# Regrouping the tiles of a one-core encoder layer: two tiles in the first weight pass, the sample alone in the last, with the first weights loaded into the gather ring

## The chip, the cores and the metric

The kernel runs on one core of a Trainium2 chip. The metric is the device time of one execution in microseconds (us), lower is better. Engines are named as the profile names them: PE (TensorE), DVE (VectorE), ACT (ScalarE), POOL (GpSimd) and SP (SyncE, which here only issues DMAs).

## The reference, cut to what matters

One layer of a streaming encoder over 1024 prompt frames and 32 sample frames, width 1024, float32:

```
h = RMSNorm(x) * g_norm1;   z = h @ w_in                  # 1024 x 3096
x = x + concat[GLA(z_gla), FoX(z_fox)] @ w_out            # gated linear attention, forgetting attention
h2 = RMSNorm(x) * g_norm2
q = h2 @ w_q                                              # 8 heads of 256
s = q . subkeys; top 16 of 128 twice, top 16 of the 256 sums -> 16 experts per head and their softmax g
x = x + sum over the 128 experts of  g * gelu(u[idx] . h2) * v[idx]
```

Each of the 128 experts of a frame is a row of 1024 values of `u` and one of `v`, fetched by index from a table of 16384 rows. Attention is causal over the prompt; the sample's 32 frames see 1024 cached keys and themselves.

## The kernel before

**Tiles.** There are 9 tiles of 128 rows: tiles 0 to 7 are the prompt, tile 8 is the sample, repeated in 4 copies that share its experts between them (32 fetches in place of 128). Tiles are grouped in `BATCHES`, here [0], [1, 2], [3, 4], [5, 6], [7, 8]. All tiles of a batch use each weight chunk while it is in SBUF. A batch takes 24 chunks (`CHUNKS`): 12 of `w_in` and 4 of `w_out` (1 MB each), 8 of `w_q` with its subkeys (1.125 MB each). They go through two buffers, `wb` (`WBUF = 2`): the chunk after next is loaded only when the matmuls of the chunk in its buffer are done.

**Front.** This is all that leads to the expert indices: for a batch, `mix_front` (norm of x, 12 chunks times the tiles of the batch of projection units, gates and their cumulative sums), `gla` tile by tile, `attend` tile by tile, `project` (4 chunks times tiles, then the second norm), and `route`: for each head and tile a unit of key scores on PE and two rounds of top 16 on DVE. The functions are generators; every engine runs its own version of each, step by step.

**Back.** There are 1056 slots (`NS`; 128 for each prompt tile, 32 for the sample). In a slot POOL issues one indirect DMA (line 734) that brings a row of u and a row of v for each of 128 frames, 1 MB, into one of 8 places of `ring`; DVE multiplies u with h2 and sums (line 1662); ACT applies gelu and scales the identity by it (lines 995 to 1002); PE adds the v rows into PSUM by a matmul with that diagonal (line 1301), or DVE adds them itself (line 1676, as `on_vector` says). A place of the ring is free for the gather 8 slots on when its v row is added. POOL waits for `routed`, which counts the finished units, at the first slot of each head.

**Order.** `front_plan` gives each front step a worth in rough microseconds (a projection unit 2.1, a GLA step 1.36, a routing step 0.37, ...) and each unit of routing a due slot, and from that the number of front steps each engine runs before the first slot (`PROLOGUE`) and up to each slot (`UPTO`):

```
for _ in range(PROLOGUE):
    next(front)
f = PROLOGUE
for s in range(NS + DRAIN):
    next(back)
    while f < (UPTO[s] if s < NS else FRONT):
        next(front)
        f += 1
```

So every engine's instruction stream is front steps woven into slots, in a fixed order. Batch b + 1 must be routed before the slots of its first tile begin.

**The norm of x.** For the first norm, `xT` (the rows transposed, chunks of 128 features on the partitions) is loaded from `dram["xT"]`, and the plain rows are loaded a second time from `dram["xr"]` into `mix` by `rows()`. ACT squares `mix` with an accumulating sum (line 767) and takes the root (769), DVE takes the reciprocal (1365). DVE multiplies `xT` with g_norm1 (1361), PE projects the 24 small columns (1039) and then the chunks (1072).

**Constants.** ACT's queue issues 23 small loads before its first activation, among them `ident`, `tri`, `less`, `fold`, `iota`, the cache's gates, the sample's GLA state and `g2`. PE and DVE wait for the first 11 (`EARLY`) before the gates.

## Time and profile before

| | |
|---|---|
| median of 3 runs | 3257.18 us (3256.09 to 3258.45) |
| profiled execution, its own time | 3259.53 us |
| its span, first to last instruction | 3257.7 us |
| mean granted TensorE clock | 0.907 |
| busy: PE / DVE / ACT / POOL | 82% / 78% / 46% / 40% |
| moved by DMA | 1269.82 MB, 390 GB/s over the span |
| of it in the gathers' queue | 1107.36 MB |

### The profile page before, as it was taken

What the parts mean: (1) busy time and instruction counts of PE and PEld (TensorE: products, weight loads), DVE (VectorE), ACT (ScalarE), POOL (GpSimd) and SP (SyncE); (2) the same over time, 40 slices, a digit from 0 to 9 for tenths busy, and PEclk for the clock granted to TensorE, in tenths of its full rate; (3) what the DMA queues carried; (4) which work ended last, traced back from release to release, by engine and by line L of the source; (5) the groups of instructions that cost most, each with busy time, mean ns of one, the idle gap of its engine ahead of it and who ended that gap; (6) DMA issues with size and microseconds to landing.
All of it is one profiled execution on the core that took longest, in us unless ns stands there. A gap on an engine that the chain in (4) does not pass through costs nothing. (4 is left out here: it accounts for less than half of the span.)

```text
span 3257.7 us, 34318 instructions
## 1 busy us (share of the span) xinstructions
PE 2673.6 (82%) x9396; PEld 1587.3 (49%) x9396; DVE 2528.8 (78%) x5522; ACT 1489.3 (46%) x3922; POOL 1290.6 (40%) x1062
## 2 busy tenths in 40 slices
PE   7768788886987888787977898888887898888777
PEld 5647456443753455444643455444643446444322
DVE  2498887999668768997677777998668766888864
ACT  2252463454235744454245654444245663444532
POOL 0024333443344434334443443444444434444443
PEclk9789758998998999998988899998998999988889
DMA  6499988999999999999999899999999999999998
GB/s 219 153 410 398 375 328 340 421 421 404 398 421 398 420 395 395 418 415 394 421 417 374 354 407 410 415 421 404 422 418 380 415 369 406 416 420 418 408 421 352
DMA packets 193753, 1269.82 MB, mean 390 GB/s; under 512 B 23720, under 2 KB 36792, under 8 KB 43032
## 3 DMA queue, kind: packets, MB, share of 16 engines
q0 software_dynamic: 152064, 1107.36, 83.4%
q1 hardware_dynamic: 36712, 154.26, 11.9%
q10 hardware_dynamic: 4784, 6.01, 0.6%
q8 instruction: 75, 1.23, 0.2%
q14 instruction: 118, 0.97, 0.1%
HBM read 1258.55 MB, written 9.00 MB: 389 GB/s over the span
## 5 line engine op out<-in xcount | busy, mean ns | idle before, releaser
L734 POOL DMA_INDIRECT uv_ring<-in_peer_uv,expert_index x1056 | 1285.8, 1218 | 1944.3 <-PE ps_acc L1301 1491.6
L1301 PE MATMUL ps_acc<-uv_ring,coef_diag 128*128 128x512 f32 x2744 | 1455.7, 672 | 451.1 <-ACT coef_diag L1000 430.5
L1662 DVE CUSTOM_DVE_ANT_0 uv_ring<-uv_ring,h_rows 128x1024 f32<-128x1024 f32 x1056 | 1281.7, 1220 | 357.5 <-DMA uv_ring<-in_peer_uv,expert_index 347.9
L1301 PEld LDWEIGHTS ps_acc<-uv_ring,coef_diag 128*128 128x128 f32 x2744 | 552.1, 212 | 1113.3 <-ACT coef_diag L1000 569.5
L995 ACT ACTIVATE gelu_u_dot_h<-u_dot_h 128x2 f32<-128x2 f32 x528 | 107.2, 203 | 1370.0 <-DVE u_dot_h L1662 1363.5
L1676 DVE SCALAR_TENSOR_TENSOR v_sums<-uv_ring,coefficients,v_sums 128x1024 f32<-128x1024 f32 x362 | 464.3, 1283 | 47.5 <-ACT coefficients L1002 42.9
L1072 PE MATMUL ps_scores<-weight_chunk,rows_T 128*128 128x256 f32 x1728 | 395.3, 384 | 18.8 <-DMA weight_chunk<-in_w_in_chunks 18.7
L1072 PEld LDWEIGHTS ps_scores<-weight_chunk,rows_T 128*128 128x128 f32 x1728 | 329.1, 192 | 98.9 <-issue 32.7
L1259 PE MATMUL ps_turn<-rows_T,weight_chunk 128*128 128x256 f32 (+1 forms) x1280 | 265.6, 362 | 2.7 <-ACT rows_T L902 2.6
L1000 ACT ACTIVATE coef_diag<-coef_diag,gelu_u_dot_h 128x128 f32<-128x128 f32 x686 | 254.8, 397 | 16.6
L1259 PEld LDWEIGHTS ps_turn<-rows_T,weight_chunk 128*128 128x128 f32 x1280 | 226.8, 194 | 54.5 <-issue 30.8
L992 ACT ACTIVATE coef_diag<-ident,expert_weight 128x128 f32<-128x128 f32 x654 | 237.5, 388 | 0.4
L995 ACT ACT_TABLE_LOAD x175 | 224.5, 1283 | 12.0 <-DVE u_dot_h L1662 8.7
L1228 PE MATMUL ps_scores<-weight_chunk,rows_T 128*128 128x256 f32 x576 | 133.8, 391 | 4.6 <-DMA weight_chunk<-in_w_out_chunks 3.9
L1137 PE MATMUL ps_scores<-k_pairs_T,mixing_or_attention 64*128 64x512 f32 (+4 forms) x240 | 124.8, 605 | 14.3 <-ACT mixing_or_attention L862 9.7
L1228 PEld LDWEIGHTS ps_scores<-weight_chunk,rows_T 128*128 128x128 f32 x576 | 113.0, 197 | 30.8 <-issue 8.8
L1511 DVE TENSOR_REDUCE neg_max<-ps_scores 128x1 f32<-128x128 f32 (+8 forms) x72 | 58.3, 811 | 86.1 <-PE ps_scores L1140 86.1
L1154 PEld LDWEIGHTS ps_out<-v_rows,mixing_or_attention 128*128 128x128 f32 x720 | 100.9, 212 | 30.2 <-issue 24.2
L1154 PE MATMUL ps_out<-v_rows,mixing_or_attention 128*128 128x64 f32 x720 | 101.1, 290 | 5.2 <-ACT mixing_or_attention L872 4.5
L1002 ACT ACTIVATE coefficients<-gelu_u_dot_h,expert_weight 128x1 f32<-128x1 f32 x370 | 100.8, 280 | 1.0
L957 ACT ACT_TABLE_LOAD x71 | 91.1, 1283 | 1.3
L1662 DVE DVE_READ_ACCUMULATOR2_ANT u_dot_h<- 128x1 f32 x1056 | 87.7, 83 | 0.0
(190 smaller groups left out, 2175.8 us busy)
## 6 DMA issues: line engine op xcount, KB each, us to landing
weight_chunk<-in_w_in_chunks SPq DMA_DIRECT2D x60, 1024.0 KB
weight_chunk<-in_w_peer_q_and_subkeys SPq DMA_DIRECT2D x40, 1152.0 KB
weight_chunk<-in_w_out_chunks SPq DMA_DIRECT2D x20, 1024.0 KB
uv_ring<-in_peer_uv,expert_index POOLq DMA_INDIRECT x1056
rows_T<-in_x_T SPq DMA_DIRECT2D x9, 512.0 KB, 44.0
mix_rows<-in_x_rows SPq DMA_DIRECT2D x9, 512.0 KB
x_mid<-in_x_rows SPq DMA_DIRECT2D x9, 512.0 KB, 13.6
out_y_p<-v_sums ACTq DMA_DIRECT2D x8, 512.0 KB
```

Source lines behind the costliest of these rows:

```text
L734: pool.indirect_dma_start(out=ring[:, s % RING, :], out_offset=None, in_=dram["uv"], in_offset=bass.IndirectOffsetOnAxis(ap=idx[:, t % IDX ...
L992: act.activation(diag[:, (GRP * g + n) % RING, :], matrix[:], ACT.Copy, scale=gw[:, t % IDX, i + n:i + n + 1]).then_inc(dgw, 1)
L995: act.activation(gel[:, g % 2, :], dots[:, g % 2, :], ACT.Gelu).then_inc(geld, 1)
L1000: act.activation(diag[:, r, :], diag[:, r, :], ACT.Copy, scale=gel[:, g % 2, n:n + 1]).then_inc(dgd, 1)
L1072: mm = pe.matmul(S[:, lo:lo + CW], xT[i][:, k, :], wb[chunk % WBUF][:, k * CW:(k + 1) * CW], start=(k == 0), stop=(k == KD - 1), skip_grou ...
L1137: pe.matmul(S[:, lo + x:lo + y], fqT[a:a + FD, pair, :], kT[a:a + FD, pair, x:y], start=True, stop=False)
L1154: mm = pe.matmul(O[:, h, :], pT[k % 2][0:blocks[n], n - 4 * q, :], v[0:blocks[n], n, h * FD:(h + 1) * FD], start=(n == 0), stop=(n == len( ...
L1228: mm = pe.matmul(S[:, 512 * (step % 3):512 * (step % 3) + CW], xT[i][:, k, :], wb[chunk % WBUF][:, k * CW:(k + 1) * CW], start=(k == 0), s ...
L1259: mm = pe.matmul(pq_ps[q % 2][:, c, 0:n * P], wb[chunk % WBUF][:, k * CW + c * DKEY:k * CW + (c + 1) * DKEY], xT_all[:, k, 0:n, :], start= ...
L1301: mm = pe.matmul(acc[:, c, :], diag[:, r, :], ring[:, r, D + c * 512:D + (c + 1) * 512], start=first, stop=False, skip_group_check=True)
L1662: dve.tensor_tensor_reduce(out=ring[:, s % RING, 0:D], in0=ring[:, s % RING, 0:D], in1=h2[:], scale=1.0, scalar=0.0, op0=ALU.mult, op1=ALU ...
L1676: dve.scalar_tensor_tensor(out=sums[:, b, :], in0=ring[:, (GRP * g + x) % RING, D:], scalar=coef[:, g % 2, x:x + 1], in1=so_far, op0=ALU.m ...
```

## The change

It does these things:

- `BATCHES` becomes [0, 1], [2, 3], [4, 5], [6, 7], [8]. There are 5 batches and 120 chunk loads as before. `front_plan` is not edited, but works from the new list.
- The first 8 chunks of the program are loaded into the 8 places of `ring` (empty until the first gather), the next 2 into `wb`, the 6 after them (the last 2 of `w_in` and the 4 of `w_out`) into places 0 to 5 of the ring again. From chunk 16 on the two buffers `wb` take turns as before. `weights(n)` tells the place, the semaphore and the count.
- `ident`, `tri`, `fold`, `less` and `iota` are views of one tensor `consts` that one DMA loads. ACT's queue issues 9 loads; PE and DVE wait for 5 of them before the gates, and DVE for the 4 others (`gla_in`) before GLA. The cache's gates, `earlier`, `identb`, `causal`, `head`, `g2` and the sample's state are loaded on SP's queue after chunk 9.
- The plain rows are not loaded into `mix` any more. ACT squares `xT` into `mix` without a sum, and PE sums the squares over the features by 8 matmuls a tile with a column of ones (`ss_ps`). DVE multiplies `xT` by g_norm1 only after the square (`x_sq`). Root and reciprocal move from the first steps to step n + 2 of `mix_front`.
- The cumulative sums over the cache's gates (`past`, `past_sums`, `past_gates`, `past_split`) come later, partly in tile 0's GLA.

```diff
-BATCHES = [[0], [1, 2], [3, 4], [5, 6], [7, 8]]
+BATCHES = [[0, 1], [2, 3], [4, 5], [6, 7], [8]]
...
+RING_END = IN_CH + OUT_CH
...
+    consts = sb("packed_consts", [P, 4 * P + 2 + TOPK])
+    ident, fold = consts[:, 0:P], consts[:, 3 * P:4 * P]
+    tri = consts[:, P:3 * P].rearrange("p (a t) -> p a t", a=2)
+    less = consts[0:NC_ROWS, 4 * P:4 * P + 2]
+    iota = consts[:, 4 * P + 2:]
+    ones = tri[:, 0, P - 1:P]
...
+    ss_ps = [O_flat[:, 2 * P + i:2 * P + i + 1] for i in range(NB)]
...
+    def weights(n):
+
+        if n < RING:
+            return ring[:, n, :], first_in[n], 16
+        if RING + WBUF <= n < RING_END:
+            r = n - RING - WBUF
+            return ring[:, r, :], first_in[r], 32
+        m = n - RING if n < RING_END else n - RING_END + WBUF
+        return wb[m % WBUF][:], wb_in[m % WBUF], 16 * (m // WBUF + 1)
+
+    EARLY, GLA_IN, LATE = 5, 4, 4
...
         def chunk(bi, c):
             n = CHUNKS * bi + c
-            b = n % WBUF
-            if n >= WBUF:
-                bu, cu = divmod(n - WBUF, CHUNKS)
+            to, here, _ = weights(n)
+            last = None
+            if n >= RING_END + WBUF:
+                last = n - WBUF
+            elif n >= RING_END:
+                last = n - RING_END + RING
+            elif n >= RING + WBUF:
+                last = n - RING - WBUF
+            if last is not None:
+                bu, cu = divmod(last, CHUNKS)
                 tiles = len(BATCHES[bu])
                 if cu < IN_CH:
                     sp.wait_ge(z_mm, IN_CH * tiles_before(bu) + (cu + 1) * tiles)
                 else:
                     sp.wait_ge(s_mm, units_before(bu) + (cu - IN_CH - OUT_CH + 1) * tiles)
             if c < IN_CH:
-                sp.dma_start(wb[b][:, 0:KD * CW], dram["w_in_chunks"][c]).then_inc(wb_in[b], 16)
+                sp.dma_start(to[:, 0:KD * CW], dram["w_in_chunks"][c]).then_inc(here, 16)
             elif c < IN_CH + OUT_CH:
-                sp.dma_start(wb[b][:, 0:KD * CW], dram["w_out"][c - IN_CH]).then_inc(wb_in[b], 16)
+                sp.dma_start(to[:, 0:KD * CW], dram["w_out"][c - IN_CH]).then_inc(here, 16)
             else:
-                sp.dma_start(wb[b][:], dram["w_q"][c - IN_CH - OUT_CH]).then_inc(wb_in[b], 16)
+                sp.dma_start(to, dram["w_q"][c - IN_CH - OUT_CH]).then_inc(here, 16)
...
-        def rows(bi, ts):
-            if bi:
-                sp.wait_ge(q_t, fills_before(ts[0]))
-            for i, t in enumerate(ts):
-                sp.dma_start(mix[i][:], dram["xr"][t]).then_inc(xr_in[i], 16)
+        def constants():
+            sp.dma_start(pastf.rearrange("p (n h) -> p n h", h=FH),
+                         io["cache_fox_logf"][0, 0].rearrange("(n p) h -> p n h", p=P)).then_inc(past_in, 16)
+            sp.dma_start(earlier, dram["earlier"]).then_inc(past_in, 16)
+            for dst, src in ((identb[:], dram["ident_b"]), (causal[:], dram["causal"]), (head[:], dram["head"]),
+                             (g2[:], io["g_norm2"].to_broadcast([P, D]))):
+                sp.dma_start(dst, src).then_inc(late_in, 16)
+            for h in range(GH):
+                sp.dma_start(S_gla[1][rows_of(h), h // 2, :], io["state_gla"][h]).then_inc(s_ld, 16)
...
-                rows(bi, ts)
             else:
                 chunk(bi, 0)
                 turned_rows(bi, ts)
             for c in range(1, IN_CH):
+                if bi == 0 and c == RING + WBUF:
+                    constants()
                 chunk(bi, c)
-            for c in range(IN_CH, IN_CH + WBUF):
+            ahead = (OUT_CH if bi == 0 else 0) + WBUF
+            for c in range(IN_CH, IN_CH + ahead):
                 chunk(bi, c)
...
-            for c in range(IN_CH + WBUF, IN_CH + OUT_CH + WBUF):
+            for c in range(IN_CH + ahead, CHUNKS):
                 chunk(bi, c)
-            for c in range(IN_CH + OUT_CH + WBUF, CHUNKS):
-                chunk(bi, c)
-                if c == CHUNKS - 3 and bi + 1 < len(BATCHES):
-                    rows(bi + 1, BATCHES[bi + 1])
...
-        for dst, src in ((ident[:], dram["ident"]),
-                         (ba[:, 0:GATES], io["b_gla_a"].to_broadcast([P, GATES])), (ba[:, GATES:], io["b_fox_f"].to_broadcast([P, FH])),
-                         (tri[:], dram["tri"]), (masks[:], dram["masks"]), (less[:], dram["less"]),
-                         (gon[:], io["g_gla_onorm"].to_broadcast([P, GV])),
-                         (gqk[:, 0, :], io["g_fox_qnorm"].to_broadcast([P, FD])),
-                         (gqk[:, 1, :], io["g_fox_knorm"].to_broadcast([P, FD]))):
+        for dst, src in ((consts[:], dram["consts"]),
+                         (ba[:, 0:GATES], io["b_gla_a"].to_broadcast([P, GATES])), (ba[:, GATES:], io["b_fox_f"].to_broadcast([P, FH]))):
             act.dma_start(dst, src).then_inc(cst, 16)
         act.wait_ge(wa0, 1)
         act.dma_start(wa[0:LR, 0:GATES], io["w_gla_a2"][0]).then_inc(cst, 16)
-        act.dma_start(wa[LR:LR + FH, GATES:], dram["ident"][0:FH, 0:FH]).then_inc(cst, 16)
-        act.dma_start(pastf.rearrange("p (n h) -> p n h", h=FH),
-                      io["cache_fox_logf"][0, 0].rearrange("(n p) h -> p n h", p=P)).then_inc(past_in, 16)
-        act.dma_start(earlier, dram["earlier"]).then_inc(past_in, 16)
-        for h in range(GH):
-            act.dma_start(S_gla[1][rows_of(h), h // 2, :], io["state_gla"][h]).then_inc(s_ld, 16)
-        for dst, src in ((identb[:], dram["ident_b"]), (causal[:], dram["causal"]), (head[:], dram["head"]),
-                         (g2[:], io["g_norm2"].to_broadcast([P, D])), (fold[:], dram["fold"]), (iota[:], dram["iota"])):
-            act.dma_start(dst, src).then_inc(late_in, 16)
+        act.dma_start(wa[LR:LR + FH, GATES:], dram["consts"][0:FH, 0:FH]).then_inc(cst, 16)
+        for dst, src in ((masks[:], dram["masks"]), (gon[:], io["g_gla_onorm"].to_broadcast([P, GV])),
+                         (gqk[:, 0, :], io["g_fox_qnorm"].to_broadcast([P, FD])),
+                         (gqk[:, 1, :], io["g_fox_knorm"].to_broadcast([P, FD]))):
+            act.dma_start(dst, src).then_inc(gla_in, 16)
         act.wait_ge(init, 2)
-        act.wait_ge(cst, 16 * EARLY)
...
-                    act.wait_ge(xr_in[i], 16 * (round_of(t) + 1))
-                    act.activation(mix[i][:], mix[i][:], ACT.Square, accum_out=ss[:, i:i + 1]).then_inc(x_sq, 1)
-                    act.wait_ge(x_sq, t + 1)
-                    act.activation(std[:, i:i + 1], ss[:, i:i + 1], ACT.Sqrt, bias=eps[:], scale=1.0 / D).then_inc(x_std, 1)
+                    act.wait_ge(xT_in[i], 16 * (round_of(t) + 1))
+                    wait(act, q_t, fills_before(t0))
+                    act.activation(mix[i][:].rearrange("p (k t) -> p k t", k=KD), xT[i], ACT.Square).then_inc(x_sq, 1)
+                if step == n + 2:
+                    for i, t in enumerate(ts):
+                        act.wait_ge(x_ss, t0 + n)
+                        act.activation(std[:, i:i + 1], ss_ps[i], ACT.Sqrt, bias=eps[:], scale=1.0 / D).then_inc(x_std, 1)
...
+            pe.wait_ge(c_r, len(BATCHES[0]))
...
                         mm.then_inc(zs_mm, 1)
-                if step == n + 4:
                     if bi == 0:
                         pe.wait_ge(cst, 16 * EARLY)
+                    for i, t in enumerate(ts):
+                        pe.wait_ge(x_sq, t + 1)
+                        for k in range(KD):
+                            mm = pe.matmul(ss_ps[i], mix[i][:, k * P:(k + 1) * P], ones, start=(k == 0), stop=(k == KD - 1), skip_group_check=True)
+                        mm.then_inc(x_ss, 1)
+                if step == n + 4:
...
-                if bi == 0 and step == n + 6:
+                if bi == 0 and step == n + 10:
                     past()
-                if bi == 0 and step == n + 8:
-                    past_blocks()
...
+                    w, here, loads = weights(chunk)
                     if i == 0:
-                        pe.wait_ge(wb_in[chunk % WBUF], 16 * (chunk // WBUF + 1))
+                        pe.wait_ge(here, loads)
...
+                    dve.wait_ge(x_sq, t + 1)
                     dve.tensor_tensor(xT[i], xT[i], g1[:].unsqueeze(2).to_broadcast([P, KD, P]), ALU.mult).then_inc(x_g, 1)
-                if 0 < step <= n:
-                    i, t = step - 1, ts[step - 1]
-                    dve.wait_ge(x_std, t + 1)
-                    dve.reciprocal(rstd[:, i:i + 1], std[:, i:i + 1]).then_inc(x_rs, 1)
+                if step == n + 2:
+                    for i, t in enumerate(ts):
+                        dve.wait_ge(x_std, t + 1)
+                        dve.reciprocal(rstd[:, i:i + 1], std[:, i:i + 1]).then_inc(x_rs, 1)
...
-                if bi == 0 and step == n + 7:
+                if bi == 0 and step == n + 10:
                     past_sums()
-                if bi == 0 and step == n + 9:
-                    past_gates()
-                if bi == 0 and step == n + 12:
-                    past_split()
                 yield
 
         def gla(bi, t):
             sums_at = {5: 0, 7: 1}
             rows = [fq[i], fk[i]]
             for g in range(gla_steps(t)):
+                if t == 0 and g == 1:
+                    past_gates()
+                if t == 0 and g == gla_steps(t) - 1:
+                    past_split()
                 if g == 0:
+                    if t == 0:
+                        dve.wait_ge(gla_in, 16 * GLA_IN)
+                        dve.wait_ge(c_s, SPLIT * len(ts))
```

## Rows read from the trace of the kernel before

**Rows 1.** The page, the span in 40 slices: DMA busy share in tenths, GB/s.
```profile
DMA  6499988999999999999999899999999999999998
GB/s 219 153 410 398 375 328 340 421 421 404 398 421 398 420 395 395 418 415 394 421 417 374 354 407 410 415 421 404 422 418 380 415 369 406 416 420 418 408 421 352
```

**Rows 2.** Windows: stretch, its length, engines' busy time, TensorE's clock, DMA share, GB/s.
```profile
0.00:149.00 149.00, 113.17 (x564) 92.95 (x564) 41.44 (x137) 38.34 (x86) 4.84 (x7) 0.85 0.49 171
149.00:800.00 651.00, 510.22 (x1894) 331.00 (x1895) 574.83 (x1378) 301.48 (x811) 243.51 (x204) 0.86 0.96 387
800.00:1500.00 700.00, 591.78 (x2064) 347.24 (x2063) 567.23 (x1239) 335.79 (x877) 296.38 (x241) 0.93 1.00 407
1500.00:2250.00 750.00, 633.49 (x2212) 367.35 (x2210) 597.95 (x1277) 361.62 (x927) 315.75 (x258) 0.92 0.99 402
2250.00:3257.00 1007.00, 824.91 (x2664) 448.71 (x2664) 747.37 (x1495) 452.06 (x1225) 430.08 (x353) 0.93 0.99 404
```

**Rows 3.** Waits of the whole span: total us, times, longest.
```profile
POOL uv_ring L734 <- PE ps_acc L1301: 1491.6, 598, 10.3
POOL uv_ring L734 <- DVE v_sums L1676: 183.3, 94, 7.0
POOL uv_ring L734 <- ACT expert_index L915: 143.6, 1, 143.6
```

**Rows 4.** The page's DMA issues: count, KB each, median us to landing.
```profile
rows_T<-in_x_T SPq DMA_DIRECT2D x9, 512.0 KB, 44.0
mix_rows<-in_x_rows SPq DMA_DIRECT2D x9, 512.0 KB
x_mid<-in_x_rows SPq DMA_DIRECT2D x9, 512.0 KB, 13.6
```

**Rows 5.** Timeline, first routed heads and first gathers: start, duration, what, idle before.
```profile
148.48 0.21 ACT L915 ACTIVATE expert_index<-expert_index_f 128x16 uint32<-128x16 f32 x1 [0.27 <-DVE expert_index_f L1609]
148.98 1.08 POOL L734 DMA_INDIRECT uv_ring<-in_peer_uv,expert_index  x1 [143.62 <-ACT expert_index L915]
156.58 0.22 ACT L915 ACTIVATE expert_index<-expert_index_f 128x16 uint32<-128x16 f32 x1 [1.55 <-issue]
167.75 1.58 POOL L734 DMA_INDIRECT uv_ring<-in_peer_uv,expert_index  x1 [8.64 <-PE ps_acc L1301]
```

**Rows 6.** Timeline, tile 0's norm and projection, to the first transpose of GLA.
```profile
8.16 1.23 DVE L1361 TENSOR_TENSOR rows_T<-rows_T,g_norm 128x1024 f32<-128x1024 f32 x1 [5.13 <-DMA w_in_small<-in_w_in_small]
9.53 3.58 PE L1039 MATMUL ps_out<-rows_T,w_in_small 128*24 128x128 f32 x16 [9.53 <-DVE rows_T L1361]
13.04 7.51 PE L1072 MATMUL ps_scores<-weight_chunk,rows_T 128*128 128x256 f32 x32
...
19.69 1.06 ACT L767 ACTIVATE mix_rows<-mix_rows 128x1024 f32<-128x1024 f32 x1
...
69.53 0.66 PE L1088 MATMUL ps_scores<-ident,z_gla_qk 128*128 128x128 f32 x4 [0.78 <-ACT mix_rows L797]
```

**Rows 7.** Timeline, tile 0's GLA.
```profile
51.72 0.48 DVE L1418 MEMSET mixing_or_attention<- 128x512 f32 x1
...
72.22 1.69 ACT L817 ACTIVATE mixing_or_attention<-mixing_or_attention 128x1792 f32<-128x1792 f32 x1
...
89.69 1.06 PE L1172 MATMUL ps_turn<-ident,fox_k 128*128 128x128 f32 x4
...
91.65 1.13 DVE L1499 SCALAR_TENSOR_TENSOR mix_rows<-ps_out,o_rstd,mix_rows 128x128 f32<-128x128 f32 x4
```

**Rows 8.** Timeline, from tile 0's attention output to its first query.
```profile
104.42 1.97 PE L1208 MATMUL ps_turn<-ident,mix_rows 128*128 128x128 f32 x8 [0.85 <-DVE mix_rows L1517]
...
107.12 9.92 PE L1228 MATMUL ps_scores<-weight_chunk,rows_T 128*128 128x256 f32 x32 [0.73 <-issue]
...
133.25 5.42 PE L1259 MATMUL ps_turn<-rows_T,weight_chunk 128*128 128x128 f32 x32 [0.78 <-ACT rows_T L902]
```

**Rows 9.** Windows, tile 0's attention.
```profile
95.00:107.00 12.00, 10.48 (x49) 8.29 (x47) 2.35 (x7) 5.05 (x21) 0.00 (x0) 0.53 0.01 1
```

More of the change, by code:

```diff
@@ L472, in stream @@
     xT_in = [sem(f"x_T_loaded{i}") for i in range(NB)]
[L473 removed]
     res_in = [sem(f"x_residual_loaded{i}") for i in range(NB)]
     wb_in = [sem(f"weight_chunk_loaded{b}") for b in range(WBUF)]
+    first_in = [sem(f"first_weights_in_ring_loaded{r}") for r in range(RING)]
     init = sem("inited")
@@ L1218, in project @@
                     chunk = CHUNKS * bi + IN_CH + c
+                    w, here, loads = weights(chunk)
                     if i == 0:
-                        pe.wait_ge(wb_in[chunk % WBUF], 16 * (chunk // WBUF + 1))
+                        pe.wait_ge(here, loads)
                     if c == 0:
@@ L1227, in project @@
                     for k in range(KD):
-                        mm = pe.matmul(S[:, 512 * (step % 3):512 * (step % 3) + CW], xT[i][:, k, :], wb[chunk % WBUF][:, k * CW:(k + 1) * CW],
+                        mm = pe.matmul(S[:, 512 * (step % 3):512 * (step % 3) + CW], xT[i][:, k, :], w[:, k * CW:(k + 1) * CW],
                                        start=(k == 0), stop=(k == KD - 1))
@@ L1251, in route @@
                         chunk = CHUNKS * bi + IN_CH + OUT_CH + j
+                        w, here, loads = weights(chunk)
                         if c == 0:
-                            pe.wait_ge(wb_in[chunk % WBUF], 16 * (chunk // WBUF + 1))
+                            pe.wait_ge(here, loads)
                             if j < 2:
@@ L1266, in route @@
                     chunk = CHUNKS * bi + IN_CH + OUT_CH + j
+                    w, here, loads = weights(chunk)
                     pe.wait_ge(pq_ev, q + 1)
```

27 lines of the change are left out of this document (11 added, 16 removed).

## The prediction

> **What bounds the kernel now.** I read the 40 slices first. From the third slice on the DMA engines are busy nine tenths or more, and the rate stands at 420 to 422 GB/s in 9 of 40 slices and never passes 422 [rows 1]. So 421 is what the memory side gives, and every slice below it is a loss that can be counted. Then the windows, cut at the times where a batch's projection begins [rows 2]: up to 149 us 171 GB/s, then 387, 407, 402 and 404. There are two parts, then: a prologue of 149 us in which nothing is gathered, and 3108.7 us (3257.7 - 149.0) of gathers, weights and stores. Bytes moved by 149 us are 149 x 171 = 25.5 MB; 1269.8 - 25.5 = 1244.3 MB are left, which at 421 would take 2955.6 us. The gather phase loses 153 us against that. By stage: 651 x (1 - 387/421) = 53 up to 800 us, 700 x (1 - 407/421) = 23, 750 x (1 - 402/421) = 34, 1007 x (1 - 404/421) = 41, of which some 6 are the last sums and stores. The waits say who holds the gathers back: POOL waits for PE's adds 1491.6 us and for DVE's 183.3, most of it just pacing by the ring, and once, 143.6 us, for the first expert index [rows 3]. That single wait is the prologue [rows 5].
>
> In the prologue the chain is PE's projection, GLA (PE, DVE and ACT in turns), attention, `project`, one routed head [rows 6 to 8]. No gather can hide any of it.
>
> **The prologue with two tiles.** The planner's own rule, worked through for the new list, runs 239 front steps before the first slot, where it ran 140: both tiles are mixed and attended before the first gather. Stage by stage, against the 149:
>
> - Start: PE begins at 9.5 us, once DVE has weighed xT (1.23 us) [rows 6]. Now ACT's square (1.06) comes before that; ACT's queue is shorter, so the square is not as late as its 19.7 us of before. Start at 10.7. The small projection is 3.6 us for a tile in the cold start; for two I take 5.4. The new sums of squares are 16 matmul rows a tile like these: bounds 1.8 (half of 3.6, the other clock) and 3.6 a tile, I take 3.7 for both. PE's chunks begin at 19.8 us.
> - Projection: 24 units at 3.75 us (7.51 for two) are 90 us, and some 4 for gates and cumulative sums. Before, 12 units needed 45 us of a stretch of 56.5 (13.0 to 69.5), so some 8 to 11 us were waits for the two weight buffers; 10 chunks now stand ready without any wait and this goes to nothing. End at 114.
> - GLA: tile 0 takes 20.1 us up to attention's first transpose (69.5 to 89.7) [rows 7]. Tile 1 costs more than that: DVE built tile 0's level arguments from 51.7 us on under the projection, while for tile 1 this can begin only when DVE has finished tile 0 (92.8). From tile 0's rows: 3.4 for clearing and arguments, 1.7 for the exponential, then the 19 from its end at 73.9 to 92.8: 24 us. The cache's gates add 1.5 on DVE. End at 160. Bounds for tile 1: 20 and 26.
> - Attention: tile 0 takes 17.4 us (89.7 to 107.1). Tile 1 has 2 key blocks where tile 0 has 1. PE was busy 10.5 of 12 us at a granted clock of 0.53 there [rows 9], so it is bound by PE at 1.2 GHz. Twice the work at that clock would be 28 us less the filling, some 26; at 2.4 GHz some 15. I take 22. End at 199.
> - `project`: from its first unit to the first query it was 26.1 us (107.1 to 133.3) [rows 8]. Of this four units are 17.4, the first two 4.96 each (9.92 for two), the others 3.75, and 8.7 are the second norm, transposes, copies and a wait for a chunk. Now 8 units, two at 4.96 and six at 3.75, are 32.4, plus 7.6 for the rest without the wait, plus 1 for the second tile's. End at 240.
> - Query and first routed head: 15.7 us (133.3 to 149.0). The query covers 256 columns now: +2.3. First gather at 257 to 258 us; I take 257, so **+108 us**. With the bounds above on their low sides and on their high sides: 243 and 272.
>
> That PE has no buffers to wait for in its 24 units speaks for 3.75 us throughout. The Trainium skill, "TensorE: Matmul & The Clock Gate", section "Loop structure matters more than you think", says that matmuls stay at the full clock while they follow each other and drop to half when a DMA wait stands between them; the trace agrees (0.53 in the stretch after GLA). By it tile 1's attention, which waits for no DMA but for ACT and DVE, could be either; both are in my bounds.
>
> **The gather phase.** It has the same 1056 gathers and, after the prologue, again the chunks of four batches and some of the first one's `w_q`.
>
> - Bytes: `mix_rows<-in_x_rows`, 9 times 512 KB, is gone [rows 4]; 8 of the 9 lay in this phase: 4.2 MB / 421 = **-10 us**. The second tile's transposed rows, residual and stores move into the prologue, and one `w_q` chunk moves out of it: no difference.
> - Evenness: by the planner's costs the front work beside 32 slots was 53, 55, 54 and 47 in tile 0's slots and 34 to 35 later; now it is 34 to 35 from the first slot and 27 in the sample's batch. So the stretch up to 800 us, which lost 53, becomes like the later ones. For the new batches I take the losses of the ones most like them: [0, 1]'s routing 6, [2, 3] 21, [4, 5] 28, [6, 7] 34, [8] 21 with the end: 110, against the 151 that I counted. That is **-41 us**. Bounds: -10 (the losses belong to the work, not to its density) and -75.
> - Start: DVE runs three routed units before its first dot, where it ran two, 8.1 us each (148.5 to 156.6), while the ring holds 8 gathers. The first free place came 18.8 us after the first gather [rows 5]; it will come after 27, when the 8 gathers (8 x 1.05 MB / 421 = 20 us) have landed. **+5 us**.
> - The norm: at the head of each batch ACT's square now waits for xT, which takes 44.0 us to land, where the plain rows were loaded early; x_mid of the same 512 KB lands in 13.6 [rows 4]. DVE, with dots behind it in its stream, waits for that square, and at step n + 2 for PE's sums and ACT's root. It waited for xT before too, so what is added is 1.06 of ACT, up to 3.6 of PE for a pair, and a table load: 2 us a batch for four batches, **+8 us**; bounds 0 (the ring's 20 us cover it) and +16.
>
> The Trainium skill, "DMA: Bandwidth & Descriptors", section "Queues, rings and completion order", says that each DMA engine goes round the queues with work packet by packet. This speaks against the new norm: a transfer of many small pieces beside gathers of long ones gets few bytes a turn, and the trace agrees (44.0 against 13.6). Taken at its face, each batch's norm would start as late as xT lands; this is the rival of the late rows below.
>
> Constants in one tensor, and the others moved to SP's queue behind chunk 9: I take nothing. What hides them is the projection, 90 us before GLA needs any; chunks 10 and up wait behind 10 more loads on SP, with 50 us to spare. If ACT's queue did not get shorter, the square would come at its old 19.7 us and cost 9.
>
> **Sum.** Span 3257.7 + 108 - 10 - 41 + 5 + 8 = 3327.7; with the 1.8 us that the execution's own time (3259.5) has over its span 3329.5; the median of the runs stands 2.35 under the profiled execution, so 3327. A cross-check by pace: [3, 4] took 700 us for about 243 slots, [5, 6] 750 for 257; with 257 us of prologue, 202 for the first 72 slots, then 242, 256, 292 and 194 slots at such paces, I get 3335. I predict **3329 us**, 2.2% slower.
>
> **Rivals.**
>
> - Evenness pays for the prologue. If the gather phase ran at 421 but for some 45 us, it would be 1240.1 / 421 = 2946 + 45 = 2991, and the time 3249: faster. It decides from losses under 55 us (of 153). For it: windows of a whole routing stage run at 420 to 422. Against: every batch after the first, at the density the new plan has, lost 23 to 41, and it would have to be about 10.
> - A cheaper prologue, or more of the loss gone: 240 us and 70 us of gain in place of 41: 3283, slower by 0.8%.
> - Late rows and a lone batch. ACT, DVE and PE are held at each batch's head by 15 us (half of the 30 by which xT lands later than x_mid), uncovered by the ring, and the sample's 12 chunks of `w_in`, used once each in 31 slots in place of 48, hold PE for another 10: 3329 + 60 + 10 = 3399.
> - No change: prologue and gains cancel to 7 us; nothing singles it out.
>
> **Numbers.** What tells from no change is about 0.2%. Forecast (3300 to 3360) 0.66; cheaper prologue or more evenness (3264 to 3300) 0.15; late rows (3360 and up) 0.11; no change 0.03; faster 0.05. So slower 0.92. The range takes in the forecast with the bounds of the terms and half of its neighbours: 3280 to 3366.
>
> **What would show it.** The first row of line 734 at 243 to 272 us, with GLA taking about 44 us and attention 39. In the slices after it 400 GB/s and more where 375, 328 and 340 stood. The total down by about 4.7 MB. DVE idle at the heads of batches before it weighs xT, released by ACT's square, or before the reciprocal, released by ACT's root, if the norm costs. I am wrong if the first gather comes before 230 us (units, GLA and attention of two tiles overlapping more than the rows of one tile can show), or if the gather phase runs over 413 GB/s throughout.

## The result, and the profile after

The changed kernel takes 3318.2 us (median of 4 runs, 3314.3 to 3331.7) against 3257.8 us of before (4 runs, 3256.1 to 3265.5): 1.0186 of it, 95% interval 1.0167 to 1.0205. So it is slower by 1.9%; 3329 was forecast, within 3280 to 3366. The profiled execution took 3316.9 us, its span is 3315.1.

From the page of the changed kernel, the DMA share and rate in 40 slices of 82.9 us, and the queue of the gathers:

```profile
DMA  6108999999999989999999989999999999989998
GB/s 237 55 1 349 418 412 421 403 386 419 421 418 415 415 365 421 402 371 400 417 418 420 415 356 421 398 411 417 419 421 421 409 415 415 417 332 415 421 421 355
q0 software_dynamic: 152064, 1107.36, 81.3%
```

Against [rows 1] three things can be read. The dead stretch ahead of the gathers is three slices and not two, and in the third of them 1 GB/s is moved: nothing is left to load while tile 1 is attended. The 375, 328 and 340 of tile 0's slots are gone; behind the prologue four slices run at 403 to 421, one at 386, and five more at 415 to 421. And there is one deep slice late, 332, that the kernel before did not have there. 1265.12 MB are moved where it was 1269.82: the 4.7 MB of plain rows.

The same kernel's windows, cut at the first gather (the second begins 6 us behind it) and at the heads of its batches (columns as in [rows 2]):

```profile
0.00:255.00 255.00, 217.85 (x1042) 181.97 (x1042) 71.31 (x223) 66.01 (x150) 4.84 (x7) 0.83 0.28 100
261.00:460.00 199.00, 154.72 (x436) 84.12 (x434) 192.82 (x567) 97.07 (x292) 82.74 (x69) 0.88 0.98 400
460.00:1150.00 690.00, 539.23 (x1917) 325.86 (x1916) 595.06 (x1254) 320.40 (x845) 298.49 (x242) 0.91 1.01 412
1150.00:1890.00 740.00, 624.71 (x2192) 367.87 (x2192) 592.37 (x1274) 357.73 (x918) 311.39 (x255) 0.91 0.99 403
1890.00:2715.00 825.00, 691.37 (x2389) 397.78 (x2389) 654.55 (x1362) 387.55 (x1002) 356.84 (x292) 0.92 0.99 409
2715.00:3315.00 600.00, 455.92 (x1552) 246.30 (x1550) 417.47 (x819) 250.90 (x699) 235.16 (x196) 0.90 0.97 398
```

By 255 us 255 x 100 = 25.5 MB are moved, as many as by 149 us before [rows 2]. The gather phase is 3315.1 - 255.0 = 3060.1 us where it was 3108.7: the change gives back 48.6 us of the 106.0 that the prologue grew by.

The prologue in the changed kernel's timeline (start, duration, what, idle before), with the rows that answer to [rows 5 to 8]:

```profile
18.65 4.35 PE L1064 MATMUL ps_out<-packed_consts,mix_rows 128*128 128x1 f32 x32
22.86 13.34 PE L1094 MATMUL ps_scores<-uv_ring,rows_T 128*128 128x256 f32 x48
...
112.66 0.66 PE L1110 MATMUL ps_scores<-packed_consts,z_gla_qk 128*128 128x128 f32 x4 [0.78 <-ACT mix_rows L814]
132.94 1.06 PE L1110 MATMUL ps_scores<-packed_consts,z_gla_qk 128*128 128x128 f32 x4
156.96 1.06 PE L1196 MATMUL ps_turn<-packed_consts,fox_k 128*128 128x128 f32 x4
172.72 1.97 PE L1232 MATMUL ps_turn<-packed_consts,mix_rows 128*128 128x128 f32 x8 [0.85 <-DVE mix_rows L1548]
200.39 1.97 PE L1232 MATMUL ps_turn<-packed_consts,mix_rows 128*128 128x128 f32 x8 [0.85 <-DVE mix_rows L1548]
202.16 29.64 PE L1253 MATMUL ps_scores<-uv_ring,rows_T 128*128 128x256 f32 x128
237.31 7.14 PE L1285 MATMUL ps_turn<-rows_T,weight_chunk 128*128 128x256 f32 x32 [0.89 <-ACT rows_T L919]
254.97 1.08 POOL L757 DMA_INDIRECT uv_ring<-in_peer_uv,expert_index  x1 [249.62 <-ACT expert_index L932]
...
282.27 1.44 POOL L757 DMA_INDIRECT uv_ring<-in_peer_uv,expert_index  x1 [17.15 <-PE ps_acc L1328]
```

Chunks begin at 22.9 us (19.8 forecast), GLA at 112.7 (114), attention at 157.0 (160), `project` at 202.2 (199), the query at 237.3 (240), the first gather comes at 255.0 (257), and the first free place of the ring 27.3 us later (27).

And two waits of the whole span that are new or changed (total, times, longest):

```profile
PE ps_scores L1161 <- DMA neg_c_parts_rows<-scratch_negc_past: 24.3, 1, 24.3
POOL uv_ring L757 <- DVE v_sums L1707: 108.3, 76, 5.8
```

The second was 183.3 us [rows 3]: the share that went with tile 0's crowded slots. The first is the deep slice. With the sample alone in the last batch, its cached keys, gates and values are asked for on SP's queue only after the stores of its own gates and keys, which wait for the end of its GLA; attention follows at once, and PE stands for 24.3 us, with all adds of the ring behind it.

### The profile page after: what moved, and what is told of

The parts are those of the page before. It is cut to its first block and busy times, and to the rows that moved or that the text cites. A ratio compares the mean times of both kernels' runs of the same rounds, so it can differ in the third digit from the quotient of the medians.

```text
span 3315.1 us, 34618 instructions
## 1 busy us (share of the span) xinstructions
PE 2689.4 (81%) x9552; PEld 1608.9 (49%) x9552; DVE 2529.3 (76%) x5519; ACT 1481.2 (45%) x3910; POOL 1294.2 (39%) x1062
## 2 busy tenths in 40 slices
DMA packets 191915, 1265.12 MB, mean 382 GB/s; under 512 B 23289, under 2 KB 35977, under 8 KB 41193
## 5 line engine op out<-in xcount | busy, mean ns | idle before, releaser
L1707 DVE SCALAR_TENSOR_TENSOR v_sums<-uv_ring,coefficients,v_sums 128x1024 f32<-128x1024 f32 x359 | 460.0, 1281 | 29.9 <-ACT coefficients L1019 27.3
L1094 PE MATMUL ps_scores<-weight_chunk,rows_T 128*128 128x256 f32 x1408 | 331.9, 392 | 26.3 <-DMA weight_chunk<-in_w_in_chunks 15.8
L1094 PEld LDWEIGHTS ps_scores<-weight_chunk,rows_T 128*128 128x128 f32 x1408 | 276.4, 198 | 95.8 <-issue 26.1
L1009 ACT ACTIVATE coef_diag<-packed_consts,expert_weight 128x128 f32<-128x128 f32 x689 | 249.9, 388 | 0.3
L1161 PE MATMUL ps_scores<-k_pairs_T,mixing_or_attention 64*128 64x512 f32 (+4 forms) x240 | 118.6, 578 | 39.7 <-DMA neg_c_parts_rows<-scratch_negc_past 24.3
L1253 PE MATMUL ps_scores<-weight_chunk,rows_T 128*128 128x256 f32 x448 | 102.4, 384 | 2.3 <-DMA weight_chunk<-in_w_out_chunks 2.2
L1253 PEld LDWEIGHTS ps_scores<-weight_chunk,rows_T 128*128 128x128 f32 x448 | 86.4, 193 | 25.3 <-issue 9.7
L974 ACT ACT_TABLE_LOAD x70 | 89.8, 1283 | 1.2
## 6 DMA issues: line engine op xcount, KB each, us to landing
uv_ring<-in_w_in_chunks SPq DMA_DIRECT2D x10, 1024.0 KB, 13.2
rows_T<-in_x_T SPq DMA_DIRECT2D x9, 512.0 KB, 44.2
```

The source lines that it names most:

```text
L1009: act.activation(diag[:, (GRP * g + n) % RING, :], matrix[:], ACT.Copy, scale=gw[:, t % IDX, i + n:i + n + 1]).then_inc(dgw, 1)
L1094: mm = pe.matmul(S[:, lo:lo + CW], xT[i][:, k, :], w[:, k * CW:(k + 1) * CW], start=(k == 0), stop=(k == KD - 1), skip_group_check=True)
L1161: pe.matmul(S[:, lo + x:lo + y], fqT[a:a + FD, pair, :], kT[a:a + FD, pair, x:y], start=True, stop=False)
L1253: mm = pe.matmul(S[:, 512 * (step % 3):512 * (step % 3) + CW], xT[i][:, k, :], w[:, k * CW:(k + 1) * CW], start=(k == 0), stop=(k == KD - 1))
L1707: dve.scalar_tensor_tensor(out=sums[:, b, :], in0=ring[:, (GRP * g + x) % RING, D:], scalar=coef[:, g % 2, x:x + 1], in1=so_far, op0=ALU.m ...
```

## The experiments

All kernels but e3, e6 and the one before load the first weights into the ring. "First gather" is line 757's first row (or its like) in the kernel's profile, "gather phase" the rest of its span. Two profiles with an identical prologue (the changed kernel and e7) have their first gather at 255.0 and 250.1 us, so a difference of 5 us there says nothing by itself. 2.7 of it are the clock of one execution: PE's first three units, the same 48 rows of the trace, took 13.3 us in the changed kernel (granted clock 0.79) and 10.6 in e7 (1.00). Ratios are to the kernel before on the same chip, whose median was 3257.8 beside the changed kernel, 3259.5 beside e1 to e4, 3260.4 beside e5 to e8, 3261.9 beside e9 and e10, and 3262.6 beside e11. So where two kernels ran in different company, I give their difference by the ratios (one thousandth is 3.26 us). The intervals make such a difference good to some 6 to 10 us.

| kernel | grouping | norm | median us | ratio, 95% interval | first gather | gather phase |
|---|---|---|---|---|---|---|
| before | old | old | 3257.8 | | 149.0 | 3108.7 |
| e6 | old | old, no ring | 3257.8 | 0.9992 (0.9980 to 1.0003) | 149.2 | 3106.8 |
| e5 | old | old | 3245.8 | 0.9960 (0.9945 to 0.9975) | 140.4 | 3102.1 |
| e1 | old | new | 3271.6 | 1.0037 (1.0023 to 1.0051) | 143.6 | 3126.2 |
| e4 | new | old | 3309.5 | 1.0146 (1.0126 to 1.0166) | 245.0 | 3063.8 |
| changed | new | new | 3318.2 | 1.0186 (1.0167 to 1.0205) | 255.0 | 3060.1 |
| e3 | new | new, no ring | 3318.4 | 1.0176 (1.0159 to 1.0193) | 252.1 | 3072.5 |
| e2 | new | new, cache early | 3306.5 | 1.0142 (1.0125 to 1.0159) | 254.9 | 3055.4 |
| e8 | new | old, cache early | 3302.0 | 1.0124 (1.0098 to 1.0151) | 245.7 | 3052.5 |
| e7 | new, [2, 3] crowded | new | 3363.4 | 1.0324 (1.0298 to 1.0350) | 250.1 | 3105.4 |
| e9 | old | new, root later | 3273.6 | 1.0046 (1.0032 to 1.0060) | 143.4 | 3123.6 |
| e10 | old | old, and the sums | 3272.7 | 1.0030 (1.0016 to 1.0044) | 145.6 | 3138.9 |
| e11 | old | new, sums and root later | 3259.8 | 0.9994 (0.9982 to 1.0007) | 140.3 | 3113.2 |

The last two columns are of one profiled execution each; those of e2, e3, e7 and e10 stand 6 us over, 8 over, 6 under and 14 over their medians.

**e1, the old grouping.**

```diff
-BATCHES = [[0, 1], [2, 3], [4, 5], [6, 7], [8]]
+BATCHES = [[0], [1, 2], [3, 4], [5, 6], [7, 8]]
```

> The changed kernel with the batches [0], [1, 2], [3, 4], [5, 6], [7, 8] of before; all its other parts stay. Theory of the forecast: the regrouping is what costs, because tile 1 is mixed and attended before the first gather. Then the first gather comes at about 143 us (PE's chunks from 16.5, 12 units without waits for a buffer to 64, GLA 20, attention 17, project 25, first head 16), the rate in the slots of tile 0 falls back to 330 to 375 GB/s, and the time is about 3249 us, some 8 us under the kernel before. Rival: the other parts (norm from transposed rows, constants moved to SP) hold a good share of the 60 us; then it stays above 3275 us.

Ratio 1.0037, the first gather at 143.6 as expected; but the time, 3271.6 us, is close to the rival's 3275 and far from the 3249 of the theory. So the regrouping costs 49 us of the 61 (1.0186 - 1.0037), by 111 us of prologue against 66 us of gather phase. But the old grouping with the rest of the change is not faster than the kernel before: its gather phase is 17 us longer although it loads 4.7 MB less. Something in the rest costs, and the theory had no place for it.

**e2, the sample's cache early.**

```diff
+            if TILES in ts:
+                cache()
             stores(ts)
             residual(bi, ts)
-            if TILES in ts:
-                cache()
```

> The changed kernel with the loads of the sample's cached keys, gates and values issued ahead of the stores of the last batch's gates and keys instead of behind them, some 50 us earlier. Theory: PE's 24.3 us wait for the cached gates starved the ring; the two 50 us windows after it ran at 296 and 389 GB/s, which is 19 us lost at 421. So 3318 - 19 = 3299 us. Rival: those windows are bound by the sample's attention anyway (only the place of the loss moves): 3312 to 3318 us.

1.0142 against 1.0186: 14 us (by the intervals some 6 to 22), between the 19 of the theory and the at most 6 of the rival. PE's wait for the cached gates is gone from the trace; in windows of this kernel the sample's attention is

```profile
2890.00:2940.00 50.00, 34.00 (x82) 13.52 (x80) 36.55 (x57) 22.82 (x59) 20.17 (x15) 0.80 1.02 416
2940.00:2990.00 50.00, 45.50 (x194) 24.41 (x192) 36.67 (x50) 30.17 (x65) 20.82 (x19) 0.97 0.92 366
```

where the changed kernel had 296 and 389 GB/s in 2900 to 2950 and 2950 to 3000 us. The hole is closed, and a shallower one stays (366), so part of the loss seems to be the attention's own.

**e3, no ring for the first weights.** `weights(n)` returns the two buffers for every chunk, `chunk` waits for the one two back, and `constants()` stands behind chunk 1.

> The changed kernel with all weight chunks through the two buffers from the start, as before the change (the cache's gates and late constants then go behind chunk 1). My prediction counted that chunks standing ready in the ring take away the 8 to 11 us of waits in the projection and about 1 in project: then the first gather comes some 10 us later and the time is 3328 us. Rival: with two tiles a chunk feeds PE for 7.5 us, longer than a load takes, so two buffers do as well: the first gather moves by 0 to 4 us, and the time by as much.

3318.4 us, the same as with the ring, and the first gather at 252.1 us against 255.0. In the profile's waits up to there no row of PE waiting for a weight chunk is left. The rival is right: with two tiles a chunk feeds PE for 7.5 us, and a load takes less. The credit that the forecast gave to the ring belongs to the pairing. (The two ratios differ by 3 us in the ring's disfavour, which is within their intervals.)

**e4, the norm of before.** `rows()` and the load of plain rows back on SP's queue, ACT's square with its sum, and

```diff
-                        for k in range(KD):
-                            mm = pe.matmul(ss_ps[i], mix[i][:, k * P:(k + 1) * P], ones, start=(k == 0), stop=(k == KD - 1), skip_group_check=True)
-                        mm.then_inc(x_ss, 1)
```

> The changed kernel with the norm of x as before: plain rows loaded into the mixing buffer, ACT's square with its sum, no sums of squares on PE. By the terms of the prediction: 9 x 0.5 MB more to load (+10 us), the chain at each batch's head gone (-8 us), PE's 4.4 us of sums gone from the prologue: 3316 us, about the same. Rival: the new chain was covered by the ring and costs nothing in the gather phase: then the old norm is slower, 3320 to 3326 us.

1.0146 against 1.0186: the new norm costs 13 us, where the theory had a cost of 2 and the rival a gain of 2 to 8; neither holds. The first gather moves by 10 us to 245.0: PE's chunks begin at 16.8 us in place of 22.9, and the first three units take 10.6 us in place of 13.3. Those last 2.7 us are not the sums' doing, as e7 has the sums too and took 10.6; against e7's 250.1 the prologue is 5 us shorter.

**e5, old grouping and old norm; e6, the same without the ring.** Both are made of the edits above.

> The changed kernel with the batches and the norm of x of before; the first weights in the ring and the packed constants stay. The old grouping alone had its first gather at 143.6 us but a gather phase of 3126 us against 3109 of before, its windows at the batches' heads at 339 and 321 GB/s against 372 and 366. Theory: the new norm holds DVE and PE at each head, by more than I counted (8 us in all), and costs in the prologue too. Then the first gather comes at about 139 us, the gather phase falls back to 3109 us, and the time is 3247 us, 10 us under the kernel before. Rival: the late cumulative sums or the constants are what costs: then the gather phase stays near 3126 us and the time at 3265 us.

> As the run before, but with all weight chunks through the two buffers: of the change only the packed constants and the later cumulative sums over the cache are left. Theory: with one tile a chunk feeds PE for 3.7 us, less than a load takes, so here the ring matters: without it the first gather comes 8 to 11 us later (about 149 us), and the time is that of the kernel before, 3257 us. Rival: the ring buys nothing here either (as with two tiles, where the first gather came at 252.1 us without it and 255.0 with it): 3247 us.

Both as expected: 3245.8 us, first gather 140.4, and 3257.8 us, first gather 149.2. Three steps can be read now. Constants in one tensor and the later sums over the cache: nothing (e6 against before). The ring: 12 us by the medians, 10 by the ratios, with one tile in the first batch (e5 against e6), nothing that can be measured with two (e3). The norm: 25 us with the old grouping (e1 against e5), 13 with the new. e5 beats both kernels.

**e7, crowding the second batch.**

```diff
-        due += [(base, SLOTS * t - 12) for t in ts if t]
+        due += [(base, SLOTS * t - 12 if ts[0] != 2 else SLOTS + 44) for t in ts if t]
```

> The changed kernel with one number of the plan changed: batch [2, 3] is due 84 slots earlier (at slot 172 in place of 244 and 372), so its front work lies in slots 54 to 160 in place of 72 to 213, at 45 planner's units per 32 slots in place of 34. No operation, byte or prologue is changed. Theory (evenness): losses come from density; the stretch to slot 160 loses 15 to 20 us more, of which the thinner stretch behind it gives back little: 3328 to 3338 us. Rival: losses belong to the work itself and only move: 3315 to 3321 us.

1.0324 against 1.0186: 45 us slower, past the 10 to 20 of the theory. The work and the loads are equal, so what costs is where the work lies. But the edit does one thing more than its text says. `on_vector` lets the engine that adds a v row depend on the kind of front step beside the slot (`BESIDE`), so a moved plan also moves adds between DVE and PE: worked out from both kernels, DVE adds 73 rows in tile 0's slots where it added 67, 33 for 43 in tile 1's and 50 for 42 in tile 2's, 369 for 367 in all. Density and this shift were not tried apart. In windows of e7, and then of the changed kernel:

```profile
255.00:700.00 445.00, 335.65 (x1235) 216.00 (x1234) 406.33 (x940) 200.30 (x528) 160.96 (x136) 0.84 0.95 374
700.00:1150.00 450.00, 375.00 (x1217) 217.97 (x1216) 365.47 (x880) 207.45 (x581) 187.25 (x154) 0.93 0.97 398
```

```profile
255.00:700.00 445.00, 322.60 (x1108) 202.65 (x1109) 400.21 (x931) 182.11 (x510) 188.19 (x150) 0.86 0.99 402
700.00:1150.00 450.00, 376.92 (x1274) 212.37 (x1272) 393.35 (x915) 236.91 (x634) 197.81 (x165) 0.94 1.01 415
```

28 GB/s of 421 over 445 us are 30 us, 17 over 450 us 18 us. The first is the crowded stretch. The second is thinner than in the changed kernel, 31 of the planner's units for 34, and lost all the same; but those 18 us come back in the next window (1150 to 1650 us: 411 GB/s against 396), as the plan moves the next batches too, up to slot 752. So by 1650 us some 30 are lost, those of the crowded stretch. The other 15 lie later; 8 of them can be seen from 2150 to 2650 us (409 against 416), and nothing shows why.

**e8, the best that the new grouping gave.**

It joins the edits of e2 and e4.

> The new grouping with the norm of x of before and the sample's cached rows loaded early. Alone the one gave 8.7 us and the other 11.7 us. If they are independent: 3318 - 20 = 3298 us, still 1.2% above the kernel before, so that what is left is the longer prologue (first gather at 245 us against 149). If the old norm's gain lay in the sample's batch too, less: 3303 to 3307 us.

1.0124: 20 us less than the changed kernel, as expected by the ratios. With both mended the new grouping is 1.2% slower than before and 56 us slower than e5 on the same chip, whose first gather comes 105 us earlier.

**e9, e10 and e11: what in the new norm costs.** e9 moves the root and the reciprocal to later steps, e10 leaves the old norm and adds the matmuls, whose sums nobody reads (ACT's copy of the small projection waits for them), e11 is e9 with the sums, and by them the root, a step later too. ACT's root, then DVE's reciprocal in e9:

```diff
-                if step == n + 2:
+                if step == n + 3:
                     for i, t in enumerate(ts):
                         act.wait_ge(x_ss, t0 + n)
...
-                if step == n + 2:
+                if step == n + 4:
                     for i, t in enumerate(ts):
                         dve.wait_ge(x_std, t + 1)
```

PE's sums in e11, taken out of the step of the small projection:

```diff
+                if step == n + 2:
                     for i, t in enumerate(ts):
                         pe.wait_ge(x_sq, t + 1)
```

> The old grouping with the new norm (3271.6 us; with the old norm 3245.8), and ACT's root moved from step n + 2 to n + 3 and DVE's reciprocal to step n + 4, so that DVE goes on with dots while PE makes the sums. Theory A, the wait: DVE's 6 us wait for the root at each batch's head delays the dots behind it; then most of the 26 us come back, 3250 to 3260 us. Theory B, the burst: PE's 3.7 us of sums right behind the small projection and ahead of the first unit hold the adds back (POOL waited 12.9 us for an add there, 8.2 with the old norm); then 3266 to 3273 us.

> The old grouping with the old norm (3245.8 us), and PE makes the sums of squares of the new norm in the same place besides, and nobody uses their values; ACT's copy of the small projection waits for them. No root or reciprocal waits for them. Theory B, the burst: most of the 26 us appear, 3260 to 3270 us. Theory A, the wait for the root: only the prologue's share and PE's time appear, 3248 to 3254 us.

> As the run with the root later (3273.6 us), and PE's sums of squares moved too, from step n + 1, where they stand between the small projection and the first unit, to step n + 2, behind the first unit; ACT's copies and root at n + 3. The same instructions, spread. If the length of the burst in one step is what costs, POOL's longest wait at the heads falls back to 8 or 9 us and most of the 26 us return: 3250 to 3260 us. If PE's time or its clock after such matmuls costs wherever they stand: 3266 to 3274 us.

Ratios 1.0046, 1.0030 and 0.9994. DVE's wait for the root, which was the mechanism of my term, costs nothing that can be measured (e9 against e1). The matmuls, with the old norm in place, bring 23 of the 25 us (e10 against e5), some 5 of them in the prologue (145.6 against 140.4). That ACT's copy waits for them is not what holds the first add: in the rows of e1 below PE goes from the sums to the unit and on to the adds without idle time. Spread over two steps the same matmuls cost some 17 us less (e11 against e9). The head of a batch shows it. e1's timeline, then e5's:

```profile
816.57 4.46 PE L1057 MATMUL ps_out<-rows_T,w_in_small 128*24 128x128 f32 x32
820.96 3.73 PE L1064 MATMUL ps_out<-packed_consts,mix_rows 128*128 128x1 f32 x32
824.55 5.39 PE L1094 MATMUL ps_scores<-weight_chunk,rows_T 128*128 128x256 f32 x16
829.78 1.88 PE L1328 MATMUL ps_acc<-uv_ring,coef_diag 128*128 128x512 f32 x4
...
832.43 1.05 POOL L757 DMA_INDIRECT uv_ring<-in_peer_uv,expert_index  x1 [12.92 <-PE ps_acc L1328]
```

```profile
798.80 4.83 PE L1065 MATMUL ps_out<-rows_T,w_in_small 128*24 128x128 f32 x32
803.56 3.72 PE L1097 MATMUL ps_scores<-weight_chunk,rows_T 128*128 128x256 f32 x16
807.12 1.88 PE L1331 MATMUL ps_acc<-uv_ring,coef_diag 128*128 128x512 f32 x4
...
809.78 1.92 POOL L768 DMA_INDIRECT uv_ring<-in_peer_uv,expert_index  x1 [8.15 <-PE ps_acc L1331]
```

In one front step PE goes 13.2 us without an add in the one (816.6 to 829.8), 8.3 in the other: 3.7 of sums, and 1.7 by which the unit right behind them is slower (granted clock 0.69 from 824.5 to 830.0 us, and in these 5.5 us the DMA engines are 8% busy, at 33 GB/s). POOL, 8 gathers ahead at most, stands 12.9 against 8.2 us. POOL's waits for PE around the second and third head (780 to 850 and 1490 to 1560 us) have their longest at 12.9 and 13.0 in e1, 12.9 and 13.1 in e9, 13.7 and 12.9 in e10, but 8.2 and 6.7 in e5 and 7.2 and 6.5 in e11. The first of these windows in e1, e5 and e11:

```profile
780.00:850.00 70.00, 55.03 (x195) 33.76 (x194) 49.82 (x99) 27.45 (x75) 26.54 (x21) 0.88 0.86 349
```

```profile
780.00:850.00 70.00, 60.40 (x231) 41.42 (x232) 46.82 (x77) 28.78 (x73) 25.96 (x23) 0.93 0.91 371
```

```profile
780.00:850.00 70.00, 60.37 (x228) 39.10 (x227) 48.37 (x86) 27.55 (x71) 27.55 (x22) 0.87 0.91 357
```

e11 has neither the long wait nor e5's rate: it gets more than half of the loss back. Two things changed in it together. Adds now stand between the small projection and the sums and part the burst, and the unit behind the sums is fast: 3.70 us at the second, third and fourth head, where it took 5.39, 6.39 and 3.70 in e1 and 5.39, 6.50 and 5.39 in e9. How much of the 17 us is the burst of sums itself, and how much this slower unit, no run tells apart. What is left of the norm's price (11 us, e11 against e5) was not taken apart further.

## Why the prediction was right, and which of its terms missed

**The prologue** (+108 forecast, +106.0 in the trace). The mechanism held. That the sum came so close is in part luck: single stages were off and made up for each other. The projection with its gates was 89.8 us (94 forecast). Tile 1's GLA was 24.0 us (132.9 to 157.0; 24 forecast), for the reason given: DVE cleared the place of its level arguments at 136.1 us, right behind tile 0's last step. Tile 1's attention was 27.7 us (172.7 to 200.4), above the 22 I took and above my bound of 26: the granted clock was 0.50 over the whole of it, and the low clock, not a value between, was the right case. From `project` to the query it was 35.1 us (41 forecast), of which the 8 units were 29.6 (32.4 forecast). The start was 3 us later: PE began at 12.1 us (10.7 forecast), the small projection took 6.6 (5.4) and the sums 4.4 (3.7). The bounds given for the first gather, 243 and 272, do not quite come out of the terms: the stated low sides of sums, GLA and attention add up to 246, the high sides to 267. 255.0 lies within either pair.

**The ring.** The step that gave the 8 to 11 us of buffer waits to "10 chunks now stand ready" named the wrong cause. The waits do go, but e3 shows that they go without the ring as well, by two tiles a chunk. The sum was not hurt; a reader who took the ring for the gain would have kept the wrong part. It is worth 10 to 12 us, and only where one tile uses a chunk (e5 against e6).

**Bytes** (-10). 4.7 MB are gone, as counted, but the gain of 10 us cannot be seen: e10 loads the plain rows beside the sums, e1 has the sums alone, and they stand at 1.0030 and 1.0037 with intervals that overlap.

**The norm** (+8 for the chain, a bound of +16). This is the term that was mis-sized, with the wrong mechanism. The two terms together were forecast at -2; the new norm costs 25 us with the old grouping, of which 3 are in the prologue (143.6 - 140.4), and 13 with the new one, of which 5 to 10 are in the prologue (250.1 or 255.0, against 245.0; the forecast had about 5 there, for square and sums). So in the changed kernel itself the gather phase lost only 3 to 8 us by it, and it is the old grouping that shows what the term had wrong. The chain of waits that I priced (xT, square, root, reciprocal) costs nothing that can be measured (e9), the sums cost 23 (e10). I counted PE's sums as up to 3.6 us for a pair, took 2 us a batch for the whole chain and let the ring cover the rest; but the ring's cover was already used up at a batch's head, where POOL stood 8.2 us without them, and then a longer burst is idle DMA: four heads with a wait 4.7 us longer, as at the second (12.9 against 8.2), would be an estimated 19 us, about what e10 lost behind its prologue (23 - 5). Why it costs less with the new grouping stays open; the windows there are less crowded, but no run isolates that.

**Evenness** (-41). With the old norm on both sides the gather phase is 3102.1 in the old grouping and 3063.8 in the new (e5, e4): -38. In it are the later start of the adds (5 forecast, 8.5 measured: 27.3 against 18.8) and the wait for the sample's cache (14, e2). If these simply add up, the rest is some -38 - 8.5 - 14 = -60 us, between the forecast and its bound of -75. It is not evenness alone: by the planner's worths, worked out from both kernels, the front work that is left behind the prologue is also less, 1040 in place of 1116, since tile 1's moved into the prologue, and DVE adds 67 rows in tile 0's slots where it added 81. That a denser stretch costs at equal work is what e7 speaks for, and more strongly than I had it, save for the shift of adds named there; how the -60 divides was not tried. The losses of the changed kernel's own windows against 421 GB/s are 10, 15, 32, 24 and 33 us, 113 in all, where 6, 21, 28, 34 and 21 were forecast: the sum of 110 is close, its parts are less so, and the last holds the sample's wait.

**The sample alone, and late rows.** The rival of late rows did not come. `xT` lands late in the changed kernel too (a median of 44.2 us), but in the waits of its whole span only ACT's first square waits for it, 7.6 us in the prologue. For the 12 chunks used once PE waits 5.5 us in the sample's batch. The trouble came from the cached keys' place on SP's queue, a wait that I did not name. The planner spread that batch's steps anew, but the order written out by hand kept the loads behind the stores. 14 us (e2).

The Trainium skill, "TensorE: Matmul & The Clock Gate", section "Loop structure matters more than you think", had matmuls stay warm unless a DMA wait stands between them; I left both cases open by it. I wrote that the trace agrees, and that was read wrongly: in the 0.53 of [rows 9] the DMA share is 0.01, and from tile 0's GLA to `project` (69 to 107 us) no engine waits for a DMA. Tile 1's attention speaks against DMA waits as the only cause: none was waited for, PE was idle for 1.5 of 28 us, waiting for DVE and ACT, and the clock was 0.50.

## What to carry to other kernels

When one engine's ring sets the pace of the rest of the program, the first thing to price in a regrouping is what now stands ahead of its first transfer: here 106 us were paid for 49, and the two mendings tried (e8) did not reach e5, which keeps the short prologue. A buffer ahead is only worth what the consumer would else have waited for, so measure it against the time that one load feeds the consumer (3.7 us with one tile, 7.5 with two). And in an engine's fixed order the length of one uninterrupted burst can count more than the engine's total (e11 has the matmuls of e9 and takes some 17 us less): look at the longest wait at such places, and split the burst before taking work off it.

## What the runs showed of the hardware that I had not expected

- PE can be nearly always busy and still be granted half its clock. In the changed kernel, tile 1's attention (windows: PE, PEld, DVE, ACT, POOL, clock, DMA share, GB/s), and then `project`:

```profile
173.00:201.00 28.00, 26.46 (x99) 18.53 (x99) 4.29 (x10) 9.33 (x28) 0.00 (x0) 0.50 0.00 0
201.00:232.00 31.00, 30.80 (x135) 26.61 (x133) 3.11 (x8) 3.92 (x6) 0.00 (x0) 0.92 0.00 1
```

- Matmuls with a single moving column cost as much as ones with 128: 32 rows of the trace took 3.73 us at e1's head, and 32 of 128 columns took 3.74 to 3.84 us in the queries of the kernel before. All three stretches had a granted clock of 1.00.
- The unit of 256 columns right behind the small projection and the sums took 5.39 us in place of 3.72, the granted clock being 0.69 while it ran. With an add and another unit ahead of the same sums it did not slow down. e11 at the same head:

```profile
816.58 3.63 PE L1066 MATMUL ps_out<-packed_consts,mix_rows 128*128 128x1 f32 x32
820.07 3.70 PE L1096 MATMUL ps_scores<-weight_chunk,rows_T 128*128 128x256 f32 x16
```

Why the clock fell in the one and not in the other these runs do not show.
